# A gated row kept in the residual's staging row, and two vector subtractions moved later

### Which function is being tuned?

```python
def conv_ffn(x, w_up, conv_w, conv_b, w_down, buf):
    T = x.shape[1]
    up = x @ w_up                                   # (T, 1024) @ (1024, 5632)
    padded = jnp.concatenate([buf.astype(up.dtype), up], axis=1)
    h = conv_b + padded[:, 0:T] * conv_w[0]
    for j in range(1, CONV_W):                      # CONV_W = 3
        h = h + padded[:, j:j + T] * conv_w[j]
    val, gate = jnp.split(h, 2, axis=-1)
    out = (jax.nn.silu(gate) * val) @ w_down        # (T, 2816) @ (2816, 1024)
    return out, padded[:, -(CONV_W - 1):]
```

### Which lines change?

The gated row of pair 0 is written to `RS`, the row in which the residual is staged later, instead of `hb[0]`; its remainder (`gated_lo(0)`) is formed in pair 3, ahead of `gate(2)`, instead of in pair 1, between the remainders of T30 and T20. The remainder of A12 for pair 2 leaves the end of pair 1 and stands in pair 2 behind the remainders of T10 and T11; those of S4 and A22, which stood between T10 and T11, now follow it. Two waits of ACT are fitted to the new order: `evacuate_tile` waits for the gated row instead of its remainder, and `tap(2, 0)` for the first remainder formed, which now is that of row 1.

```diff
@@ def a_row(j)
-            return RS[:, :] if j == held_row else hb[0][:, :]
+            return RS[:, :] if j in (0, held_row) else hb[0][:, :]
@@ evacuate_tile (ACT)
-                    act.wait_ge(a_lo, j)
+                    act.wait_ge(a_ready, j)
@@ tap (ACT)
-                    act.wait_ge(a_lo, j)
+                    act.wait_ge(a_lo, j if j > PLAIN else 1)
@@ DVE, pair 1 (kind == "up" and j < PLAIN)
                     low("T30")
-                    gated_lo(j - 1)
                     low("T20")
...
                     low_up(k, "S1")
-                    low_up(k, "A12")
@@ DVE, pair 2 (kind == "up" and j == PLAIN)
                     conv(j - 1, 1)
                     low("T10")
-                    low_up(j, "S4")
-                    low_up(j, "A22")
                     low("T11")
+                    for x in ("A12", "S4", "A22"):
+                        low_up(j, x)
                     low_up(k, "A11")
@@ DVE, later pairs behind an up pair
                         if k:
                             low_up(k, "A11")
+                        if j == PLAIN + 1:
+                            gated_lo(0)
                         gate(j - 1)
```

### What did one profiled run look like?

The page is one execution under the profiler, slowest core; times in us unless marked ns, Lnnn a source line. Parts: engine busy times, 40 slices in busy tenths (PEclk is TensorE's granted clock), DMA queues, the critical chain, the costliest instruction groups (busy, mean ns, idle before and its releaser), DMA issues.

```text
span 1194.4 us, 24472 instructions
## 1 busy us (share of the span) xinstructions
PE 1164.5 (97%) x9910; PEld 1124.9 (94%) x9910; DVE 814.8 (68%) x1497; ACT 509.5 (43%) x852; POOL 180.1 (15%) x152
## 2 busy tenths in 40 slices
PE   8999999999889999999999999999999999999997
PEld 8998889998888999999999999999999999999996
DVE  6995777667887567799637863586458744786547
ACT  5411212346755446665314541455125521554336
POOL 5210000100000245200210021001200030001365
PEclk9999999999999999999999999999999999999999
DMA  8341323526344411311372127322731254122503
GB/s 298 112 131 51 86 84 121 180 87 198 119 127 162 178 37 59 120 37 46 99 265 82 49 64 275 108 56 56 247 127 55 56 193 180 56 56 60 209 19 125
DMA packets 84816, 139.33 MB, mean 117 GB/s; under 512 B 26360, under 2 KB 52504, under 8 KB 84696
## 3 DMA queue, kind: packets, MB, share of 16 engines
q1 hardware_dynamic: 84704, 137.77, 35.5%
HBM read 97.89 MB, written 40.03 MB: 115 GB/s over the span
## 4 chain that ended last, share of the span: by engine, by line
PE 82%; DVE 10%; ACT 3%; issue 2%; DMA 2%; SPq 0%; POOL 0%; POOLq 0%; ACTq 0%; DVEq 0%
PE psum L1997 31%; PE psum L1969 15%; PE psum L1680 13%; PE psum L1699 6%; PE psum L2080 6%; PE psum L1757 3%; PE psum L1669 2%; DMA st<-in_xT 1%; DVE QK L2413 1%; DVE R L2613 1%; PE psum L1810 1%; PE psum L1792 1%; DVE XL L2242 1%; PE psum L1805 1%; PE psum L1877 1%
## 5 line engine op out<-in xcount | busy, mean ns | idle before, releaser
L1997 PE MATMUL psum<-XH,wh 128*128 128x258 f32 x640 | 181.4, 283 | 2.7 <-DVE TR L2618 1.5
L1997 PE MATMUL psum<-XH,wl 128*128 128x258 f32 x640 | 181.0, 283 | 0.0
L1997 PE MATMUL psum<-TR,wh 128*128 128x258 f32 x640 | 180.9, 283 | 0.0
L1997 PE MATMUL psum<-XL,wh 128*128 128x258 f32 x640 | 179.8, 282 | 0.0
L1610 POOL TENSOR_TENSOR wl<-raw,wh 128x512 fp32r<-128x512 f32 (+2 forms) x36 | 57.7, 1608 | 567.3 <-ACT wh L1281 556.6
L1997 PEld LDWEIGHTS psum<-XH,wh 128*128 128x128 f32 x640 | 121.0, 189 | 3.4 <-issue 3.4
L1969 PE MATMUL psum<-AH,wl 128*128 128x344 f32 x384 | 123.1, 320 | 0.0
L1969 PE MATMUL psum<-AL,wh 128*128 128x344 f32 x384 | 123.0, 320 | 0.0
L1969 PE MATMUL psum<-AH,wh 128*128 128x344 f32 x384 | 122.9, 320 | 0.0
L1997 PEld LDWEIGHTS psum<-XL,wh 128*128 128x128 f32 x640 | 121.5, 190 | 0.0
L1997 PEld LDWEIGHTS psum<-XH,wl 128*128 128x128 f32 x640 | 120.9, 189 | 0.0
(11 more groups left out here) (414 smaller groups left out, 2799.1 us busy)
## 6 DMA issues: line engine op xcount, KB each, us to landing
raw<-in_w_up SPq DMA_DIRECT2D x44, 512.0 KB, 4.0
ub<-rscr SPq DMA_DIRECT2D x16, 516.0 KB, 5.1
rscr<-ub SPq DMA_DIRECT2D x16, 516.0 KB, 3.0
raw<-in_w_dn SPq DMA_DIRECT2D x32, 256.0 KB, 3.2
raw<-in_w_units SPq DMA_DIRECT2D x15, 512.0 KB, 4.3
fscr<-st SPq DMA_DIRECT2D x10, 516.0 KB, 3.0
R<-in_xT SPq DMA_DIRECT2D x8, 516.0 KB, 6.2
RS<-rscr SPq DMA_DIRECT2D x8, 516.0 KB, 4.0
```

Of the source, the lines that this page charges most:

```text
L1997: ins = nc.tensor.matmul(psum[:, bank, 0:QW], a[:, k * P:(k + 1) * P], x, start=(start and p_ == 0), stop=(stop and p_ == 2), skip_group_c ...
```

### How long did it take before?

| What | us |
|---|---|
| median of 3 runs | 1195.88 (1194.61 to 1196.43) |
| the profiled execution's own time | 1196.14 |
| its span in the profile | 1194.4 |
| PE busy in the span | 1164.5 (97%) |
| DVE busy | 814.8 (68%) |
| ACT busy | 509.5 (43%) |
| granted TensorE clock | 0.995 of full speed |

### Faster or slower?

Run time stayed within half a per cent, up by 0.39%.

The changed kernel takes 1200.73 us (median of 5 runs, 1199.62 to 1202.37), the kernel before 1196.24 us (median of 5, 1194.61 to 1197.29): the ratio is 1.0039, 95% interval 1.0027 to 1.0051, 4.5 us more. The profiled execution is the slowest of the five, with 1202.37 us and a span of 1200.7 us.

The account below looks back on a forecast made before the run. The prediction took PE to bound the kernel; two vanishing stops (about 1.5 us gained taken alone), P51 3.4 us later, some 0.8 us back and 0.6 us cost summed to about +3 us: 1198.9 us, range 1196.6 to 1200.4.

Parts of the forecast that it names:

- the load of pair 3's first weight tile starts about 5 us later: A12's remainder, which frees the raw buffer for pair 3's first tile, ends near 529.6 instead of 524.55, 5 us later.
- the two stops of 0.86 and 0.67 us ahead of P50 and P51 nearly to vanish: In pair 2, T10 comes about 0.75 us earlier and T11 directly behind it; taken alone, about 1.5 us gained.
- the gated row's removal would give little, 0.15 us: In DVE's queue ahead of T10, removing gated row 0 gains an estimated 0.15 us; T20's remainder waits for ACT's high part.
- the late load would hold P51 through ACT's queue: In pair 2, U21 stands behind A11's delayed copy in ACT's queue; P51 starts near 534.4 instead of 530.99, 3.4 us later.
- the gated row's remainder, ahead of the gate in pair 3, would cost 0.6 us: Gated row 0's remainder, now ahead of pair 3's gate, may cost 0.6 us.
- some 0.8 us may come back: In pair 3, PE's next stop of the kind ahead of P51 shrinks, which may return some 0.8 us.
- about +3 us: The sum of the forecast's gains and losses for the whole kernel: about 3 us slower.

### Why was the prediction right in its direction and too small?

The forecast was slower, 1198.9 us with a range up to 1200.4; the measured time is 1200.73 us, 4.5 us above the kernel before instead of 3. (The kernel before itself measured 0.4 us more than the 1195.88 us that the forecast started from.) The main cause is the one that was forecast: the load of pair 3's first weight tile starts about 5 us later relative to pair 2, because it waits for the remainder of A12, which the change puts behind those of T10 and T11. In the kernel before, with that load alone delayed and nothing else altered, the time was 1200.16 us (ratio 1.0035, 1.0021 to 1.0049); with the change's gated row alone it was 1196.48 us (ratio 1.0004, 0.9995 to 1.0014). What the forecast left out is that PE runs slow behind the stop, 2.0 us in the trace; how much of the 1.5 us by which the loss was forecast too small comes from that is not settled.

Point by point (P50 and P51 are the seventh and eighth of the fourteen matmul groups of a pair; a take is ACT's copy of a group's product out of PSUM):

- That T10 and T11 would come early enough for the two stops of 0.86 and 0.67 us ahead of P50 and P51 nearly to vanish: right. After the change the first is no longer noted, and T11 is ready before PE gets to P51, so that only the load's stop is left there.
- That the gated row's removal would give little, 0.15 us, since T20's remainder waits for ACT's high part: right. In the trace after, DVE stands idle 0.94 us ahead of that remainder, and with the gated row alone the first stop shrank by 0.19 us.
- That the late load would hold P51 through ACT's queue, where take U21, which P51 needs, stands behind the copy that waits for the load, 3.4 us: right. From pair 2's first matmul to P51 the trace before has 12.04 us (518.95 to 530.99), that after 15.26 us (520.33 to 535.59): 3.2 us more. With the takes that PE needs moved ahead of the waiting copy, and DVE's work likewise, PE had no stop in pair 2 and the kernel took 1198.41 us (ratio 1.0018), though the load was as late.
- That the gated row's remainder, ahead of the gate in pair 3, would cost 0.6 us: right in the stop it makes (that ahead of P30 in pair 3 went from 0.20 to 0.71 us), though the row alone left the time where it was.
- That some 0.8 us may come back, as PE's next such stop in pair 3 shrinks: in the changed kernel it did, 0.87 us, at the stops ahead of P60 and P50.
- The step that failed is the sum of these, "about +3 us": it lets PE run on at its full rate behind the stop, with no term for a slower one and no reason for leaving it out. After its stop PE ran 20 matmuls 0.215 us apart instead of 0.12, and with the first one behind the stop lost 2.0 us more.

The starts of PE's groups give these terms. The lines show P60, P50 and P30 of pair 3, first before, then after.

```profile
546.09 0.36 PE L1997 MATMUL psum<-TH,wh 128*128 128x258 f32 x1 [0.44 <-DVE wl L2661]
551.56 0.36 PE L1997 MATMUL psum<-XH,wh 128*128 128x258 f32 x1 [0.94 <-ACT ub L1332]
557.75 0.36 PE L1997 MATMUL psum<-XH,wh 128*128 128x258 f32 x1 [0.20 <-ACT ub L1332]
```

```profile
552.09 0.28 PE L1997 MATMUL psum<-TH,wh 128*128 128x258 f32 x1
557.30 0.36 PE L1997 MATMUL psum<-XH,wh 128*128 128x258 f32 x1 [0.73 <-ACT ub L1332]
564.01 0.36 PE L1997 MATMUL psum<-XH,wh 128*128 128x258 f32 x1 [0.71 <-ACT ub L1332]
```

Counted from pair 2's first matmul, and against the kernel before (us; the last column is the growth of the stretch from pair 2 to the last down-projection):

| Execution | P51 | slow matmuls behind it | P60 and P50 | P30 | sum | stretch |
|---|---|---|---|---|---|---|
| forecast | 3.4 | none | -0.8 | 0.6 | 3.2 | |
| the change (1200.73 us) | 3.22 | 2.01 | -0.87 | 0.52 | 4.88 | 4.8 |
| the order of the remainders alone, the gated row as before (1200.88 us) | 3.50 | 2.55 | -0.87 | 0.01 | 5.19 | 5.1 |
| the load alone delayed (1200.16 us) | 3.71 | 1.52 | -0.65 | 0.01 | 4.59 | 4.5 |
| the change, PE kept at work in the stop (1199.76 us) | 3.46 | 0.04 | 0.51 | 0.51 | 4.52 | 4.4 |

The last row shows that the 2.0 us can't simply be taken off. With 36 unread matmuls in the stop the clock stayed up, but then nothing came back ahead of P60 and P50, and the time was that of the change within the noise, 1199.76 us (ratio 1.0038 against 1.0039, each with 0.0012 to either side). Whoever comes last there sets the pace, PE or DVE, and DVE is late by the same load: its first sum of pair 3 needs both weight tiles, the second tile's load is issued 1.85 us behind the first (before: 5.14 us), and the sum starts 4.70 us after that issue (before: 3.62 us), 2.7 us later than before relative to pair 2. From that sum to the remainder of A12, which starts the next pair's load, DVE took 13.32 us before and 13.33 us with PE kept at work; in the changed kernel it took 14.99 us, because there it waited for the slow PE:

```profile
546.53 0.42 DVE L2701 TENSOR_TENSOR ub<-ub,psum 128x258 f32<-128x258 f32 x1 [0.47 <-PE psum L1997]
547.97 0.42 DVE L2701 TENSOR_TENSOR ub<-ub,psum 128x258 f32<-128x258 f32 x1 [1.02 <-PE psum L1997]
```

So in the changed kernel PE's slow matmuls held up pair 3. What they cost in the end stays open: 0.4 us by the one execution with PE kept at work, in which the second load took 0.9 us longer and the next pair's first load 0.4 us longer; about 1.7 us (14.99 - 13.32) as an estimate for loads as quick as the changed kernel's.

### What carries over to other kernels?

A subtraction that looks like filler in a vector queue can be the one that frees a buffer: before it is moved, ask which transfer waits for it, and who stands behind that transfer's first reader in its queue, even if it doesn't need the data. A stop that such a load makes is won back at the next wait only as far as the other engines aren't late by the same load. The slower matmuls behind a long stop, and a second load that is now issued close behind the first, belong in that sum too.

### What did the runs show of the hardware?

- A stop of 4.7 us of a PE that had worked at a granted clock of 1.00 (2.4 GHz), with no other stop in pair 2 that the profile notes, brought the clock down to 0.50 (1.2 GHz); it came back at about 540.1, 4.5 us after work began again, and in that time 20 matmuls started 0.215 us apart. The Trainium skill (TensorE: Matmul & The Clock Gate, Part 1: The HAM clock gate) gives these two rates, 1.2 GHz when idle and 2.4 GHz when busy; the trace agrees. The windows of PE after:

```profile
528.00:532.00 4.00, 2.85 (x22) 1.00 0.02 8
532.00:536.00 4.00, 0.41 (x2) 0.66 0.88 210
536.00:540.00 4.00, 4.00 (x20) 0.50 0.15 52
540.00:544.00 4.00, 4.00 (x35) 0.99 0.00 0
```

- The kernel before already has such a place: behind its stop of 2.80 us near 366 the clock is 0.57 for three microseconds, and in the execution profiled after the change, 0.50 and then 0.53 for twice as long. In the one profiled with the load alone delayed, the same stop (2.78 us) left the clock at 1.00. So part of the time by which executions differ can come from here, in work that none of the edits touches; it was 1.3 us between the traces before and after.
- Keeping PE busy through a stop held the clock at 1.00 and saved 1.9 us of matmul time; the stretch shrank by 0.4 us, and the time didn't change by what could be told from noise (ratio 1.0038 against 1.0039). The price of a slow clock has to be read at the next waits, not at the matmuls alone.
- The load of a 512 KB tile that is issued 1.85 us behind another takes longer to reach its first reader. In four executions it was 4.70 us (the change), 5.05 us (the order of the remainders alone), 5.58 us (the load alone delayed) and 5.58 us (PE kept at work) to the start of DVE's sum; with the other one already landed it was 3.62 us (before) and 3.77 us (the gated row alone). DVE stood idle for it each time. Smaller transfers ran beside it, and their part wasn't tried apart.
